# First feed-forward row block moved among the last norm transposes, final norm spread over the tiles (Trainium2, 8 cores)

## The edit

There are two parts. First, in the loop over the tiles, where tiles 14 and 15 have no output projection left to issue, two hidden pieces each of step 0 are issued in front of `trans2(14)` and `trans2(15)`. Their Relu and square follow after the loop. The hidden pieces of all steps now start at bank 2 instead of bank 0. Second, the final norm is split: its sum of squares and square root (`final_sq`, ScalarE) are issued right after a tile's own adds, and its reciprocal, scaling and store (`final_norm`) are issued two tiles later, so that they stand between the adds of later tiles; the last two norms, or what is left in the list, come after step 31. For tile 15 the squares, the scaling and the store are done in two halves of 512 columns, the second store on ScalarE's queue.

```diff
--- before.py
+++ after.py
@@ -1121,23 +1121,29 @@
         P.dma("pool", w1c[fc % 2][:], w1v[:, :, fc * 512:(fc + 1) * 512], w=["w1c%d" % (fc % 2)])
         P.dma("pool", w2c[fc % 2][:], w2v[fc], w=["w2c%d" % (fc % 2)])
 
-    cnts = {"h": 0, "o": 0}
+    cnts = {"h": 2, "o": 0}
 
     def ffn_hidden(step):
-        fc, b = step // 4, step % 4
-        hb = step % 2
         for f in range(4):
-            pi_ = cnts["h"] % 4
-            rb = cnts["h"] % 2
-            cnts["h"] += 1
+            hidden_mm(step, f)
+            hidden_act(step, f)
+
+    def hidden_mm(step, f):
+            fc, b = step // 4, step % 4
+            pi_ = (2 + 4 * step + f) % 4
             for k in range(8):
                 op("pe", lambda e, k=k, f=f: e.matmul(pb[pi_][:, :], w1c[fc % 2][:, k, f * 128:(f + 1) * 128],
                                                      zf[:, k, b * 512:(b + 1) * 512], start=(k == 0), stop=(k == 7)),
                    r=["w1c%d" % (fc % 2)] + ["zf%d" % (b * 4 + i) for i in range(4)], w=[pbk[pi_]], sig=(k == 7))
+
+    def hidden_act(step, f):
+            hb = step % 2
+            pi_ = (2 + 4 * step + f) % 4
+            rb = f % 2
             op("act", lambda e: e.activation(rl[rb][:], pb[pi_][:, :], AF.Relu), r=[pbk[pi_]], w=["rl%d" % rb])
             tt("pool", hid[hb][:, f, :], rl[rb][:], rl[rb][:], ALU.mult, ["rl%d" % rb], ["hid%d_%d" % (hb, f)])
 
-    def ffn_out(step):
+    def ffn_out(step, each=None):
         fc, b = step // 4, step % 4
         hb = step % 2
         for ti in range(4):
@@ -1152,13 +1158,33 @@
                        r=["w2c%d" % (fc % 2)] + ["hid%d_%d" % (hb, i) for i in range(4)], w=[pbk[pi_]], sig=(f == 3))
                 sl = h[:, t, half * 512:(half + 1) * 512]
                 tt("dve", sl, sl, pb[pi_][:, :], ALU.add, ["h%d" % t, pbk[pi_]], ["h%d" % t])
+                if each is not None:
+                    each(t, half)
+
+    def final_sq(t, half):
+
+        s4, sk = ss[t % 4], "ss%d" % (t % 4)
+        if t < 15:
+            if half == 1:
+                op("act", lambda e: e.activation(sq2[:], h[:, t, :], AF.Square, accum_out=s4[:, 0:1]), r=["h%d" % t], w=["sq2", sk])
+        else:
+            op("act", lambda e: e.activation(sq2[:, 0:512], h[:, t, half * 512:(half + 1) * 512], AF.Square, accum_out=s4[:, 3 * half:3 * half + 1]),
+               r=["h%d" % t], w=["sq2", sk])
+            if half == 1:
+                tt("dve", s4[:, 0:1], s4[:, 0:1], s4[:, 3:4], ALU.add, [sk], [sk])
+        if half == 1:
+            op("act", lambda e: e.activation(s4[:, 1:2], s4[:, 0:1], AF.Sqrt, bias=epst[:, 0:1], scale=1.0 / D), r=[sk, "epst"], w=[sk])
 
     def final_norm(t):
-        s4, sk = rms(t, sq2[:], "sq2")
-        op("dve", lambda e: e.scalar_tensor_tensor(h[:, t, :], h[:, t, :], s4[:, 2:3], gfin[:], op0=ALU.mult, op1=ALU.mult),
-           r=["h%d" % t, sk, "gfin"], w=["h%d" % t])
-        P.dma("sp", bass.AP(out_d.tensor, (8 * 128 * (t % 2) + t // 2) * D, [[8 * D, 128], [1, D]]), h[:, t, :], r=["h%d" % t],
-              w=["out%d" % t], final=True)
+        s4, sk = ss[t % 4], "ss%d" % (t % 4)
+        op("dve", lambda e: e.reciprocal(s4[:, 2:3], s4[:, 1:2]), r=[sk], w=[sk])
+        for i in range(1 if t < 15 else 2):
+            cs = slice(0, D) if t < 15 else slice(512 * i, 512 * i + 512)
+            keys = ["h%d" % t] + (["hx%d" % i] if t == 15 else [])
+            op("dve", lambda e: e.scalar_tensor_tensor(h[:, t, cs], h[:, t, cs], s4[:, 2:3], gfin[:, cs], op0=ALU.mult, op1=ALU.mult),
+               r=["h%d" % t, sk, "gfin"], w=[("h%d" % t) if t < 15 else "hx%d" % i])
+            P.dma(("sp", "act")[i], bass.AP(out_d.tensor, (8 * 128 * (t % 2) + t // 2) * D + cs.start, [[8 * D, 128], [1, cs.stop - cs.start]]),
+                  h[:, t, cs], r=keys, w=["out%d_%d" % (t, i)], final=True)
 
 
 
@@ -1447,20 +1473,32 @@
             resid_add(t + 1)
         if t + 2 < 16:
             outproj(t + 2)
+        else:
+            hidden_mm(0, 2 * (t - 14))
+            hidden_mm(0, 2 * (t - 14) + 1)
         trans2(t)
 
 
     P.dma("sp", gfin[:], gfin_d.partition_broadcast(128), w=["gfin"])
-    ffn_hidden(0)
+    for f in range(4):
+        hidden_act(0, f)
+    pend = []
+
+    def each(t, half):
+        final_sq(t, half)
+        if half == 1:
+            pend.append(t)
+            if len(pend) > 2:
+                final_norm(pend.pop(0))
+
     for step in range(32):
         if step % 4 == 0 and step // 4 + 1 < 8:
             load_w(step // 4 + 1)
         if step + 1 < 32:
             ffn_hidden(step + 1)
-        ffn_out(step)
-        if step >= 28:
-            for ti in range(4):
-                final_norm((step - 28) * 4 + ti)
+        ffn_out(step, each if step >= 28 else None)
+    for t in pend:
+        final_norm(t)
     P.emit()
     return nc
```

## The program it belongs to

```python
h = h + mixed @ w_out[layer]
z = _rms_norm(h, norm_ffn_g[layer])
h = h + jnp.square(jax.nn.relu(z @ w_ff1[layer])) @ w_ff2[layer]
...
h = _rms_norm(h, norm_final_g)
return h[:, N_META:, :]
```

## Baseline

| | before |
|---|---|
| median of 3 runs (range) | 973.64 us (971.81 to 993.13) |
| profiled execution | 976.05 us; span 975.0 us on its slowest core, core 4 |
| spans of the 8 cores | 964.2 to 975.0 us |
| TensorE busy | 799.1 us (82%) |
| VectorE busy | 520.4 us (53%) |
| TensorE busy and granted clock, 500 to 510 us | 6.27 of 10 us, 1.00 |
| the same, 510 to 520 us | 7.83 of 10 us, 0.66 |
| the same, 600 to 900 us | 300 of 300 us, 1.00 |
| the same, 950 to 960 us | 6.07 of 10 us, 0.88 |
| the same, 960 to 970 us | 5.06 of 10 us, 0.67 |

### Profiler output for the unedited kernel

How to read it: one execution, slowest core, us unless ns; L and a number is a source line. 1 busy time by engine, 2 the same in 40 slices (tenths; PEclk the granted TensorE clock), 3 DMA queues, 4 the chain that set the end, 5 groups by cost and what they waited for, 6 DMA issues and landing times.

```text
span 975.0 us, 15702 instructions; the slowest of 8 cores (964.2 to 975.0 us)
## 1 busy us (share of the span) xinstructions
PE 799.1 (82%) x4584; PEld 392.5 (40%) x4584; DVE 520.4 (53%) x973; ACT 366.6 (38%) x595; POOL 383.9 (39%) x419
## 2 busy tenths in 40 slices
PE   0465666779772798669979999999999999999994
PEld 0233333335431355424544444444444444444441
DVE  5978754652888950825662334433443344334587
ACT  5776755443221352686661111111111111111353
POOL 4878740881778540200004332332324332332240
PEclk9979778899875899879998999999999999999997
DMA  8497553545129926669804232150606033060044
GB/s 244 147 223 204 119 108 86 116 76 89 27 43 109 107 33 107 143 169 239 227 3 45 42 43 45 13 75 1 87 1 82 5 34 54 3 84 1 1 173 173
DMA packets 71811, 87.27 MB, mean 90 GB/s; under 512 B 7568, under 2 KB 55824, under 8 KB 71728
## 3 DMA queue, kind: packets, MB, share of 16 engines
q1 hardware_dynamic: 56752, 66.44, 29.8%
q0 software_dynamic: 14400, 19.76, 14.7%
q10 hardware_dynamic: 576, 0.07, 0.0%
HBM read 86.56 MB, written 19.45 MB: 109 GB/s over the span
## 4 chain that ended last, share of the span: by engine, by line
PE 67%; DVE 14%; issue 8%; DMA 5%; ACT 3%; SPq 3%; DVEq 1%; POOL 0%; ACTq 0%; POOLq 0%
PE p_pb L1134 23%; PE p_pb L1149 23%; PE p_pb L1081 6%; PE p_pb L833 4%; PE p_pb L442 4%; SPq L162 3%; DVE p_pb L470 3%; DMA s_xt<-xl 2%; PE p_pb L1004 2%; DVE s_vo L470 2%; DVE s_cd L470 1%; PE p_pb L922 1%; PE p_pb L683 1%; PE p_pb L933 1%; PE p_pb L935 1%
## 5 line engine op out<-in xcount | busy, mean ns | idle before, releaser
L470 DVE TENSOR_TENSOR s_h<-s_h,p_pb 128x512 f32<-128x512 f32 x288 | 197.3, 686 | 260.5 <-PE p_pb L1149 254.7
L470 POOL TENSOR_TENSOR s_hid<-s_rl 128x512 bf16<-128x512 f32 x128 | 136.8, 1071 | 325.4 <-ACT s_rl L1137 304.4
L1149 PE MATMUL p_pb<-s_w2c,s_hid 128*128 128x512 bf16 x1024 | 229.9, 383 | 3.9 <-DVE s_h L470 3.9
L1134 PE MATMUL p_pb<-s_zf,s_w1c 128*128 128x512 bf16 x1024 | 228.2, 381 | 0.0
L1137 ACT ACTIVATE s_rl<-p_pb 128x512 f32<-128x512 f32 x128 | 76.4, 597 | 340.0 <-PE p_pb L1134 338.7
L1149 PEld LDWEIGHTS p_pb<-s_w2c,s_hid 128*128 128x128 bf16 x1024 | 100.9, 99 | 127.9 <-issue 10.9
L1134 PEld LDWEIGHTS p_pb<-s_zf,s_w1c 128*128 128x128 bf16 x1024 | 100.7, 98 | 122.1 <-issue 2.8
L833 PE MATMUL p_pb<-s_zsl,s_winv 128*128 128x512 bf16 x256 | 68.2, 430 | 17.2 <-ACT s_ust L455 11.2
L442 PE MATMUL p_pb<-s_zsl,s_winu 128*128 128x512 bf16 x256 | 71.9, 434 | 0.1
L833 PEld LDWEIGHTS p_pb<-s_zsl,s_winv 128*128 128x128 bf16 x256 | 26.7, 108 | 57.6 <-issue 37.7
L372 PE MATMUL p_pb<-s_ident,s_zt 128*128 128x128 bf16 (+1 forms) x264 | 23.1, 239 | 30.0 <-ACT s_zt L358 30.0
(11 more groups left out here) (162 smaller groups left out, 979.3 us busy)
## 6 DMA issues: line engine op xcount, KB each, us to landing
s_xt<-xl SPq DMA_DIRECT2D x32, 512.0 KB, 5.9
s_h<-xl SPq DMA_DIRECT2D x16, 512.0 KB, 17.3
s_w1c<-w_ff POOLq DMA_DIRECT2D x8, 1024.0 KB, 13.2
s_w2c<-w_ff POOLq DMA_DIRECT2D x8, 1024.0 KB, 13.8
out<-s_h SPq DMA_DIRECT2D x16, 512.0 KB, 2.7
s_wstv<-w_in SPq DMA_DIRECT2D x4, 1024.0 KB, 8.9
s_kf<-scr_rs SPq DMA_DIRECT2D x8, 384.0 KB, 16.7
s_wstu<-w_in SPq DMA_DIRECT2D x4, 512.0 KB, 11.5
```

The lines of the kernel that those rows point to most:

```text
L470: op(eng, lambda e: e.tensor_tensor(o, a, b_, op=o_), r=r, w=w)
L1134: op("pe", lambda e, k=k, f=f: e.matmul(pb[pi_][:, :], w1c[fc % 2][:, k, f * 128:(f + 1) * 128], zf[:, k, b * 512:(b + 1) * 512], start=(k ...
L1149: op("pe", lambda e, f=f, half=half: e.matmul(pb[pi_][:, :], hid[hb][:, f, ti * 128:(ti + 1) * 128], w2c[fc % 2][:, f, half * 512:(half + ...
```

## Expected

The prediction took TensorE's waits and lowered clock to bound the front, VectorE's adds and norms the tail. From 973.64 us it took 8.5 for the front and 0.3 for the tail: 965.0 us, range 959.5 to 971.0.

## On the chip

The edit saved 0.5% of the run time.

| | before | after |
|---|---|---|
| median time (range), same runs | 972.72 us (970.13 to 1080.99) | 967.69 us (966.53 to 969.37) |
| ratio after / before, 95% interval | | 0.995 (0.9936 to 0.9965) |
| profiled execution | 976.05 us | 966.53 us |

The change made the kernel 0.5% faster: by the ratio 4.9 us of 972.72, between 3.4 and 6.2 by the interval. That lies inside the predicted range and in the predicted direction, but is little more than half of the 8.8 us that the prediction summed up. Two executions of the kernel before, 993.13 and 1080.99 us, were disturbed and are left out of the ratio; without them its median is 971.70 us, 4.0 us above the median after.

The account below looks back on a forecast made before the run.

Parts of the forecast that it names:

- the 8.8 us that the prediction summed up: Whole kernel: 8.5 us from the front and 0.3 us from the tail, taken off 973.64 us.
- The front: End of the norm loop: step 0's 32 matmuls fill two 2.95 us waits at full clock; everything behind comes 8.5 us earlier.
- the tail is therefore about even: After step 30's outputs start: VectorE's last scaling ends at 971.6 us against 971.70 before; removed stalls offset two deferred norms.
- the prediction's 25.6 us of work plus 1 us of waiting: VectorE in the tail: 16 adds (11 us), 10 norms (14.6 us), plus about 1 us waiting for tile 15's squares.
- the half microsecond expected from the split store: End of the tail: the split last store may give back half a microsecond of the 3.3 us after the last scaling.
- the four terms from 505.67 us on: Front: 16 matmuls 3.5 us, transposes 0.6, 16 more matmuls 3.5, transposes 0.6; step 1 then starts near 513.6 us.
- the tail's own terms: Tail: last scaling at 971.6 us instead of 971.70, and perhaps half a microsecond back from the split store.
- the final sum: Whole kernel: 973.64 - 8.5 - 0.3, near 965 us.
- The feared other side: From step 29's outputs: gaps lower TensorE's clock, 128 matmuls take 0.4 us each, end near 985 us; no separate chance given.

## Afterwards

### Why the prediction held, and where its sum failed

The measured gain, 4.9 us (0.5%, between 3.4 and 6.2 us), is the difference of two effects in opposite directions: the early hidden matmuls save 8.7 us, and the staggered final norm costs 2.9 us in the tail, the stretch from the first output matmul of step 30 to the end (33.1 us instead of 30.2, mean of eight cores). Their difference, 5.8 us, lies inside the interval. With the hidden matmuls moved alone the kernel took 0.9909 of the time before (8.9 us less); with the norm staggered alone it took 1.0046 (4.5 us more).

The forecast of 965.0 us was missed by only 2.7 us, and 967.69 lies in the range of 959.5 to 971.0. The gain was missed by more, 4.9 us against 8.8; it was the width of the range that took this in, and the kernel before also took 972.72 us beside the changed one, where the forecast had started from 973.64.

**The front: right, in mechanism and size.** The step was that the 32 matmuls of the first row block fill two waits of 2.95 us between the last transposes, keep the clock up, and bring everything behind 8.5 us forward. From the transposes of tile 13 to the first output matmul the time fell from 23.89 to 15.15 us, 8.74 us. It has three parts, read on the slowest core of each trace. Thirty-two matmuls, 6.9 us at the upper level (32 times 0.216, from 30 steps of 64 matmuls in 414.40 us), now run in time in which TensorE had been idle. What else lies between the transposes of tile 15 and the first output matmul, 9.82 us before, takes 7.35 us now that the clock is up, 2.5 us less. Against this, the two intervals between the last three groups of transposes grew from 3.55 to 3.90 us, 0.7 us together, since 16 matmuls and the transposes take a little longer than the waits that they fill. Before, the granted clock was 0.66 in 510 to 520 us, after the two waits; after, it is 1.00 throughout. The Trainium skill says in "TensorE: Matmul & The Clock Gate", section "What's actually happening", that the clock has two states, 2.4 and 1.2 GHz, chosen by how busy TensorE has recently been. In these stretches the traces agree: matmuls of 512 columns started about 0.43 us apart after the waits, as their weight loads (PEld) in the trace before show, and 0.216 us apart in the long steps.

```profile
513.41 0.15 PEld L1134 LDWEIGHTS p_pb<-s_zf,s_w1c 128*128 128x128 bf16 x1 [0.28 <-issue]
513.84 0.15 PEld L1134 LDWEIGHTS p_pb<-s_zf,s_w1c 128*128 128x128 bf16 x1 [0.28 <-issue]
```

**The tail: the step that failed was "the tail is therefore about even".** VectorE does set the pace there, as said, and the two norms that the list of deferred norms carries from step 29 into the outputs of step 30 were counted by the prediction, at two times 1.46 us. They cost 2.0 us net: done at once after step 29's outputs, partly in the 2.0 us in which VectorE otherwise stands idle ahead of step 30's first add, they shorten the tail from 33.1 to 31.1 us. But the prediction's 25.6 us of work plus 1 us of waiting became 29.1 us, from VectorE's first add at 933.62 to the end of the last scaling at 962.71. The missing 2.5 us are four mis-sized terms:

- The halves of tile 15 cost 1.9 us of waiting, not 1: 0.92 us because the second add waited until ScalarE had read the first half (the two halves count as one tile in the kernel's own bookkeeping of dependencies), and 0.97 us because the addition of the two half sums stands on VectorE ahead of the norms of tiles 13 to 15. With undivided squares both waits were gone and the tail took 31.3 us instead of 33.1.
- The first scaling in the stretch took 1.99 us instead of 1.28, beside GpSimd's squares of step 31: 0.7 us. The trace before already showed such scalings, 2.11 and 1.80 us beside the same squares (lines below), only that they lay ahead of step 30's outputs there. The Trainium skill states in "SBUF — State Buffer", section "Who interferes with whom", that a VectorE instruction with two inputs in on-chip memory contends with a GpSimd instruction that reads that memory, and that one with at most one such input does not, outside the two-port modes. The trace agrees: the scaling, with two such inputs, was slowed, while the adds beside the same squares, whose second input is in PSUM, took their usual 0.67 to 0.69 us. No run took the overlap with GpSimd away, so this cause rests on the traces alone.
- A tile's two adds took 1.46 us up to the next reciprocal, not 1.38: a gap of 0.17 us stands between them. Over the seven tiles ahead of tile 15 that is 0.6 us, and the short addition of tile 15's two half sums brings nearly 0.1 us more.
- The last scaling in two halves took 1.41 us, which with its reciprocal is about 0.2 us more than an undivided norm.

```profile
941.31 6.00 POOL L470 TENSOR_TENSOR s_hid<-s_rl 128x512 bf16<-128x512 f32 x4 [8.05 <-PE p_pb L1134]
941.32 2.11 DVE L1158 SCALAR_TENSOR_TENSOR s_h<-s_h,s_ss,s_gfin 128x1024 f32<-128x1024 f32 x1
...
943.61 1.80 DVE L1158 SCALAR_TENSOR_TENSOR s_h<-s_h,s_ss,s_gfin 128x1024 f32<-128x1024 f32 x1
```

Of the half microsecond expected from the split store 0.4 us came: 2.9 us from the last scaling to the end instead of 3.3, means of eight cores. No run undid the split store alone.

Smaller slips of the sum decide nothing. The first add before was at 945.34 us, not 945.0; the four terms from 505.67 us on give 513.9 us, not 513.6; and the tail's own terms give back 0.6 us, where the final sum takes 0.3. The sum was worked on core 4, whose tail before, 30.8 us, was 0.6 us longer than the mean; from slowest core to slowest core the tail grew by 2.2 us, in the mean by 2.9.

**What was removed was worth less than it looked.** Before, TensorE waited 3.93 us for VectorE in the tail, and its last 16 matmuls took 6.44 us. Both are gone, but what counts is VectorE, and it had waited for TensorE for only 3.6 us in that stretch. After the change it waits 3.1 us, mostly for ScalarE and for its own last add, and has two more norms (2.9 us) to do.

**The feared other side did not come.** The prediction's strongest way to a slower kernel was that the gaps which VectorE leaves on TensorE would pull the clock down from step 29's outputs on. The clock did not fall: the granted clock is 1.00 from 905 to 955 us, although TensorE waits 1.03 us at each tile in the tail.

### What to carry to other kernels

Independent matmuls moved into short waits of TensorE save their own time and also the slow clock that would follow the waits: 6.9 us of work moved gave 8.7. When an in-order engine sets the pace of a tail, a stall that is seen on another engine is not a gain; count what the pacing engine has to do from the start of the tail on, and empty queues of deferred work before it begins rather than carry them in. Before splitting the last tile, look for instructions on the pacing engine that would wait for the halves: here the split squares put 1.9 us of waits on it, the split scaling 0.2 us of work, and the split store gave back 0.4.

### What the runs showed of the hardware beyond expectation

TensorE kept its upper clock level with short regular gaps: with 1.89 us of matmuls and waits of 1.03 us per tile, the granted clock stayed 1.00, where waits of 2.95 us between short transposes, or one of 3.93 us, were followed by matmuls at the lower level. Two scalings of 512 columns took 1.41 us where one of 1024 took 1.28. On all eight cores of every trace read here a scaling of 1024 columns took 1.28 or 1.29 us away from GpSimd's squares and 1.80 to 2.13 us beside them.
